# Row counts of the loads and products in a merged Fourier and score-maximum stage

**Profiler page.** One profiled execution on the slowest core, in us unless ns is written; L12 is line 12 of the kernel. 1 busy time (PEld: TensorE's weight loads), 2 busy tenths in 40 slices (PEclk: granted clock), 3 DMA queues, 4 the chain that ended last, 5 costly groups with the idle time before them and its releaser, 6 DMA issues. The chain is left out here.

```text
span 5560.4 us, 59472 instructions
## 1 busy us (share of the span) xinstructions
PE 4430.4 (80%) x19029; PEld 3132.4 (56%) x19029; DVE 2546.0 (46%) x3996; ACT 1791.9 (32%) x3689; POOL 928.5 (17%) x973
## 2 busy tenths in 40 slices
PE   6996689699997959965549999634578579999688
PEld 5885234366665848842016666434466567777476
DVE  4554557666664321035975445435533412222255
ACT  2221000388886222232105445312221111211255
POOL 0002000000000100000002122056600143333110
PEclk9998768699998979977558778767788589999799
DMA  3123100200002521134111110032144189999632
GB/s 111 62 69 76 50 28 17 47 23 23 23 23 76 178 99 64 56 95 124 34 43 41 22 36 7 7 93 79 58 163 141 38 324 367 367 367 363 231 114 99
DMA packets 247350, 589.56 MB, mean 106 GB/s; under 512 B 66881, under 2 KB 128519, under 8 KB 218315
## 3 DMA queue, kind: packets, MB, share of 16 engines
q1 hardware_dynamic: 194599, 313.01, 17.6%
q0 software_dynamic: 52656, 275.42, 14.0%
HBM read 458.76 MB, written 132.19 MB: 106 GB/s over the span
## 5 line engine op out<-in xcount | busy, mean ns | idle before, releaser
L999 DVE TENSOR_TENSOR C_el<-C_e,C_eh 128x512 fp32r<-128x512 f32 (+1 forms) x544 | 373.3, 691 | 254.3 <-ACT C_eh L1031 252.3
L642 DVE TENSOR_REDUCE B_mx<-B_ps 128x1 f32<-128x1024 f32 x256 | 299.7, 1219 | 166.3 <-PE B_ps L733 166.3
L1030 ACT ACTIVATE C_e<-C_psS 128x512 f32<-128x512 f32 (+1 forms) x544 | 326.9, 601 | 149.8 <-PE C_psS L1051 118.6
L1031 ACT ACTIVATE C_eh<-C_psS 128x512 fp32r<-128x512 f32 (+1 forms) x544 | 322.8, 593 | 0.0
L337 PE MATMUL A_psG<-A_wh,A_uh 128*128 128x512 f32 (+1 forms) x656 | 252.0, 384 | 22.6 <-DVE A_late L447 8.2
L2966 DVE COPY X_xT<-X_psT 128x512 f32<-128x512 f32 x64 | 44.2, 691 | 487.8 <-PE X_psT L2864 487.8
L833 PE MATMUL M_ps<-M_kb,M_qb 96*128 96x512 bf16 (+2 forms) x320 | 147.2, 555 | 149.0 <-DVE M_mx L859 78.8
L1050 PE MATMUL C_psS<-C_qs,C_kh 128*128 128x512 f32 (+1 forms) x544 | 220.6, 406 | 47.3 <-DVE C_qs L978 40.4
L338 PE MATMUL A_psG<-A_wl,A_uh 128*128 128x512 f32 (+1 forms) x656 | 248.5, 379 | 0.0
L339 PE MATMUL A_psG<-A_wh,A_ul 128*128 128x512 f32 (+1 forms) x656 | 248.4, 379 | 0.0
L2875 PE MATMUL X_psG<-X_wg,X_xT 128*128 128x256 f32 x1024 | 233.5, 381 | 5.6 <-DMA X_wu<-in_w_up_e,X_ix 5.4
(11 more groups left out here) (505 smaller groups left out, 10182.7 us busy)
## 6 DMA issues: line engine op xcount, KB each, us to landing
y<-X_y SPq DMA_DIRECT2D x64, 512.0 KB, 4.3
L_xs<-xm SPq DMA_DIRECT2D x64, 256.0 KB
A_late<-in_w_in SPq DMA_DIRECT2D x8, 1152.0 KB, 5.1
A_x<-in_x SPq DMA_DIRECT2D x16, 512.0 KB
gates<-A_late SPq DMA_DIRECT2D x16, 512.0 KB, 2.7
C_qq<-hT POOLq DMA_DIRECT2D x32, 256.0 KB
O_mixed<-attn SPq DMA_DIRECT2D x32, 256.0 KB, 3.6
O_gt<-gates SPq DMA_DIRECT2D x16, 512.0 KB, 4.7
```

Of the source, the lines that this page charges most:

```text
L642: nc.vector.reduce_max(mx[:, u // 2, u % 2:u % 2 + 1], ps[u % 2][:], AX_X).then_inc(m_done, 1)
L999: nc.vector.tensor_tensor(el[0:rows, slot], e[0:rows, slot], eh[0:rows, slot], ALU.subtract).then_inc(el_done, 1)
L1030: nc.scalar.activation(e[0:rows, slot], psS[slot][0:rows], ACT.Exp)
L1031: nc.scalar.activation(eh[0:rows, slot], psS[slot][0:rows], ACT.Exp).then_inc(e_done, 1)
```

**Timings so far.**

| | us |
|---|---|
| median of 3 runs | 5553.61 |
| lowest, highest | 5546.27, 5563.67 |
| the profiled execution | 5561.98 |
| its span | 5560.4 |
| PE busy | 4430.4 (80%) |
| DVE busy | 2546.0 (46%) |
| ACT busy | 1791.9 (32%) |
| POOL busy | 928.5 (17%) |

**Computes.**

```python
def fourier_branch(f_in, w_fmix, b_fmix):
    f = f_in.reshape(b, l, FOURIER_GROUPS, FOURIER_GROUP_DIM).astype(jnp.float32)
    fr = jnp.real(jnp.fft.fftn(f, axes=(1, 3), norm='ortho')).astype(f_in.dtype)
    out = jnp.einsum('blgc,gcd->blgd', fr, w_fmix) + b_fmix
...
def gqa_block(q_blk, k, v):
    s = jnp.einsum('bkgqd,bksd->bkgqs', q_blk, k).astype(jnp.float32) * (HEAD_DIM ** -0.5)
    p = jax.nn.softmax(s, axis=-1)
    return jnp.einsum('bkgqs,bksd->bkgqd', p.astype(v.dtype), v)
```

**Modification.** All loads and products of the Fourier part go over 128 rows (8 tiles of 128 and one of 9, filled up with zeros to 128). Queries and keys are stored twice, in rows 0 to 63 and 64 to 127, so that a score comes out doubled, and the factor behind the maximum is -0.5 instead of -1. The order of the loads changes: the keys of the first head group and the first query head come first, the second chunk's tables wait until the folding is done, and the later query heads are loaded during and after the folding. The Fourier work begins at unit 24 instead of 12.

```diff
-    JR = -(-(LF + 1) // JT)
-    LAST = LF + 1 - (JT - 1) * JR
+    LAST = LF + 1 - (JT - 1) * P
...
-    BEGIN = 12
+    BEGIN = 24
...
-        qb = st.sb("qb", [HD, NQ, S], BF16)
-        kb = st.sb("kb", [HD, NKV, L], BF16)
+        qb = st.sb("qb", [2 * HD, NQ, S], BF16)
+        kb = st.sb("kb", [2 * HD, NKV, L], BF16)
...
-                        whole = (JT - 1) * JR
-                        sp.dma_start(tab[0:JR, c % 2, t, 0:JT - 1], d[table][0:whole, at].rearrange("(j p) k -> p j k", p=JR)).then_inc(t_loaded[c], 16)
+                        whole = (JT - 1) * P
+                        sp.dma_start(tab[:, c % 2, t, 0:JT - 1], d[table][0:whole, at].rearrange("(j p) k -> p j k", p=P)).then_inc(t_loaded[c], 16)
                         sp.dma_start(tab[0:LAST, c % 2, t, JT - 1], d[table][whole:whole + LAST, at]).then_inc(t_loaded[c], 16)
...
-                    n = JR if j < JT - 1 else LAST
-                    sp.dma_start(f[0:n, j], d["fin"][j * JR:j * JR + n]).then_inc(f_loaded[j], 16)
+                    n = P if j < JT - 1 else LAST
+                    sp.dma_start(f[0:n, j], d["fin"][j * P:j * P + n]).then_inc(f_loaded[j], 16)
...
                 tables(0)
+                sp.wait_ge(folded, 2 * JT)
                 tables(1)
...
-                pool.dma_start(kb[:], d["hT"][NQ * HD:NH * HD].rearrange("(g c) s -> c g s", c=HD)).then_inc(k_loaded, 16)
-                for h in range(2):
-                    pool.dma_start(qb[:, h], d["hT"][h * HD:(h + 1) * HD, 0:S]).then_inc(q_loaded[h], 16)
+                def load_q(h):
+                    for a in range(2):
+                        pool.dma_start(qb[a * HD:(a + 1) * HD, h], d["hT"][h * HD:(h + 1) * HD, 0:S]).then_inc(q_loaded[h], 16)
+
+                for g in range(NKV):
+                    for a in range(2):
+                        pool.dma_start(kb[a * HD:(a + 1) * HD, g], d["hT"][(NQ + g) * HD:(NQ + g + 1) * HD]).then_inc(k_loaded[g], 16)
+                    if g == 0:
+                        load_q(0)
                 pool.wait_ge(i_loaded, 32)
+                pool.wait_ge(set_done, 1)
...
-                for h in range(2, NQ):
-                    pool.dma_start(qb[:, h], d["hT"][h * HD:(h + 1) * HD, 0:S]).then_inc(q_loaded[h], 16)
+                load_q(1)
...
                     nc.gpsimd.tensor_tensor(o[0:n, j], f[0:n, j], o[0:n, j], ALU.subtract).then_inc(folded, 1)
+                    if j == 3:
+                        load_q(2)
+                for h in range(3, NQ):
+                    load_q(h)
...
+                nc.vector.memset(tab[:, :, :, JT - 1], 0.0)
+                nc.vector.memset(e[:, JT - 1], 0.0)
+                nc.vector.memset(o[:, JT - 1], 0.0)
...
-                nc.vector.tensor_scalar(neg[:], neg[:], -1.0, None, ALU.mult).then_inc(n_step, 1)
+                nc.vector.tensor_scalar(neg[:], neg[:], -0.5, None, ALU.mult).then_inc(n_step, 1)
...
-                                    mm = nc.tensor.matmul(psG[h][:, 0:KC], src[0:n, j, h * P:(h + 1) * P],
-                                                          tab[0:n, c % 2, t, j], start=(j == 0), stop=(j == JT - 1))
+                                    mm = nc.tensor.matmul(psG[h][:, 0:KC], src[:, j, h * P:(h + 1) * P],
+                                                          tab[:, c % 2, t, j], start=(j == 0), stop=(j == JT - 1))
...
-                pe.wait_ge(k_loaded, 16)
...
-                        pe.wait_ge(q_loaded[h], 16)
+                        pe.wait_ge(k_loaded[h // (NQ // NKV)], 32)
+                        pe.wait_ge(q_loaded[h], 32)
```

More of the change, by code:

```diff
@@ L540, in stage_fourier_max @@
         stored = [st.sem(f"stored{k}") for k in range(2)]
-        k_loaded = st.sem("k_loaded")
+        k_loaded = [st.sem(f"k_loaded{g}") for g in range(NKV)]
         q_loaded = [st.sem(f"q_loaded{h}") for h in range(NQ)]
@@ L3322, in constants @@
     p = np.arange(P)[:, None]
-    c["fourier_back_in"] = np.minimum(L - 1, np.maximum(0, L - (115 * np.arange(LF // P + 1)[None, :] + p))).astype(np.int32)
+    c["fourier_back_in"] = np.minimum(L - 1, np.maximum(0, L - (P * np.arange(LF // P + 1)[None, :] + p))).astype(np.int32)
     c["fourier_back_out"] = np.maximum(0, L - META - (1 + p + np.array([[q * KC + s * P for q in range(NC) for s in range(3)]]))).astype(np.int32)
```

**Forecast.** Only the merged stage, 517 to 1020 us, was to change; neither engine is full there, and late tables, a stall and half clock lose time. 35 + 12 + 22 + 20 - 4 = 85 us, so 5554 - 85 = 5469 us, range 5425 to 5515.

**After the run.** New time over old: 0.9772, so faster.

| | before | after |
|---|---|---|
| median, us | 5555.43 (4 runs) | 5427.23 (4 runs) |
| lowest, highest | 5546.27, 5563.67 | 5423.41, 5436.16 |
| span of the profiled execution | 5560.4 | 5425.4 |
| merged stage in it, us | 513.05 to 1020.20 (507.2) | 511.35 to 879.37 (368.0) |

The ratio is 0.9772, with a 95% interval of 0.9752 to 0.9792. The spans differ by 135.0 us and the merged stage by 139.2 us, so the rest of the kernel differs by 4 us. The stage is counted from the issue of its first load to the issue of the first load of the stage behind it.

A forecast was written before the change was run, and what follows sets the result against it.

The forecast's parts named there:

- the slow loads: Merged stage: loads of 115 and 113 rows run on five and one of 16 DMA engines; 128 rows should use all.
- Fourier products start 35 us earlier: Front of the merged stage: with faster tables the Fourier products start at about 570 instead of 604.7, 35 us.
- Ten more units done ahead of them, 12 us: Front of the merged stage: 24 units instead of 14 done when Fourier products start, ten of 1.22 us, 12 us.
- The stall behind the third tables, 22 us: Merged stage: the third tables' load holds the store behind it, VectorE idles 21.69 us; faster tables remove it, 22 us.
- Half clock after the stall, 20 us, because the stall goes: After the stall TensorE stays at half clock to about 795 though busy, some 21 us; without the stall most goes.
- 128 rows cost no TensorE time: TensorE in the merged stage: a matmul's time goes by its columns, so products over 128 rows cost nothing more.
- The second copies delay the first score by 4 us: Start of the merged stage: second copies of queries and keys delay the first score by perhaps 4 us, sharing DMA engines.
- The strongest way to slower: Doubled loads and held-back tables start Fourier products later than 605 and stall the second chunk, longer half clock: 5580 us.

**Why the prediction held, and where its sum went wrong.**

The prediction was 5469 us, with a range of 5425 to 5515; the kernel took 5427.23 us (ratio 0.9772, 0.9752 to 0.9792). That is inside the range by only 2 us, less than the measurement's own interval, so that the range held is in part luck. The direction and the slow loads were right, but the gain was sized at 85 us and was 128, and the part on the clock rested on a wrong cause.

**The main cause.** Loads of 115 and 113 rows ran on few of the 16 DMA engines. The third tables went at a DMA share of 0.33 and then 0.07, and at 0.99 over 128 rows. With the change in place but the loads and products of the Fourier part put back to 115 rows, the kernel took 5498.05 us, ratio 0.9914, so this part is worth 0.9914 - 0.9772 = 0.0142 of the time, 79 us. With the order of the loads as before and the scores over 128 rows, the same step is again 0.9956 - 0.9816 = 0.0140, 78 us. In both pairs TensorE's pace and clock hardly differ, so it is the loads that make this gain. The Trainium skill says the same (DMA: Bandwidth & Descriptors, "Why a DMA increments its semaphore by 16 and not by 1"): a copy issued from SP uses the largest number of engines up to 16 that divides the slowest dimension on both of its sides. By that rule 115 rows get 5 engines, 113 get one and 128 get 16, and the trace agrees: 0.33 is 5.3 of 16, 0.07 is 1.1.

**The second cause, which the prediction did not have.** The score products ran over 64 rows and run over 128 now. With the scores of the changed kernel put back to 64 rows it took 5464.09 us (ratio 0.9847), so their rows are worth 0.0075 of the time, 42 us. "Busy at half clock" is the busy time of TensorE while Fourier products run, weighted in windows of 5 us by how far the granted clock was down. Five kernels with 128-row scores spent 6 to 19 us so, the three with 64-row scores 68 to 152. With 64 rows TensorE, once at half clock, could stay there for more than 50 us although it was busy without a gap (740 to 790 us before), though it also came back after some 13 us (605 to 618 us before); with 128 rows the clock was full again within about 5 to 10 us of working on scores and Fourier products together.

The mended loads alone bring less. With the old loads merely cut into 112 rows and the rest, in the kernel before, the late start and the stall were gone, but the kernel took 5519.90 us (ratio 0.9944): TensorE was busy at half clock for 152 us instead of 105. So the loads are worth 0.0056 of the time, 31 us, while scores go over 64 rows and Fourier products over 115, and 78 us while scores go over 128. Whether the scores' rows alone make this difference is not shown. The changed kernel with 64-row scores had Fourier products over 128 rows, only 68 us at half clock, and still a gain of 0.0153, 85 us; without the 24 us of the order of the loads (see below) some 61 us are left for its 128-row Fourier part, an estimate that takes the order to be worth the same there. So beside 64-row scores the Fourier products' own rows may matter to the clock as well. Put back one at a time, the Fourier part, the scores' rows and the order are worth 79, 42 and 24 us, 145 together against a gain of 128; each is good to about 11 us, so this sum alone does not show that they help each other.

The terms of the sum, one by one:

- *Fourier products start 35 us earlier.* It was 48 us: 91.7 us into the stage before, 43.7 after. The mechanism was right and the size too small.
- *Ten more units done ahead of them, 12 us.* Right by the order of units; what runs behind the last Fourier product took 66.9 us before and 49.8 after, 17 us less. With `BEGIN` and the order of the loads put back the kernel took 5452.19 us (ratio 0.9816), 24 us more than the change; these 12 us and a front that is 7 us later are in it.
- *The stall behind the third tables, 22 us.* Right: it fell from 21.69 to 2.14 us, 20 us.
- *Half clock after the stall, 20 us, because the stall goes.* The cause was wrong, and the term too small. The time busy at half clock fell from 105 to 11 us; 45% of it is lost (9.96 against 5.52 us for four units), so this is 42 us. Of the 105 us, 57 lie behind the stall, worth 25 us; the others, at 605 to 618, 690 to 715 and 845 to 882 us, were not in the sum. It did not follow from the stall: with the loads cut and the stall at 1.04 us, half clock lasted from about 679 to 753 us, with TensorE busy 10.00 of 10 us from 710 to 750. And with the stall at 25.59 us but scores over 128 rows, the clock was back 8 us after it. The pace at half clock, in the kernel before:

```profile
758.32 2.66 PE L698 MATMUL B_psG<-B_tab,B_e 115*128 115x344 f32 x4
...
768.28 2.66 PE L698 MATMUL B_psG<-B_tab,B_e 115*128 115x344 f32 x4
```

- *128 rows cost no TensorE time.* True, but half of the truth: they also save some. At full clock four units take 5.23 us instead of 5.52, which over 53 groups (266 Fourier steps, five to a group) is 0.3 x 53 = 16 us. It is the scores' rows that do it: the Fourier products at 115 rows beside 128-row scores kept 5.22 us, at 128 rows beside 64-row scores 5.52. The Trainium skill (TensorEngine Tiling (Array Packing), "Key Properties") says that changing the tiling mode drains the engine. That would fit a cost at each change between 64-row and taller products, if a 64-row product counts as another mode; no run here shows the mode or the drain by itself.
- *The second copies delay the first score by 4 us.* As a price of the copies this was right. In the new order of the loads the first score came 8.2 us into the stage with one copy and 11.8 with two; in the old order it was 11.3 and 15.4. The new order, with one key group and one head ahead of the rest, gave back what the copies cost, which the sum did not count: 11.8 after against 11.3 before is 0.5 us. The first scores of the kernel before, of the kernel after, and of the kernel after with one copy (the stages begin at 513.05, 511.35 and 513.30 us):

```profile
524.37 1.86 PE L733 MATMUL B_ps<-B_kb,B_qb 64*128 64x512 bf16 x4 [15.34 <-DMA B_qb<-hT]
...
523.12 1.49 PE L746 MATMUL B_ps<-B_kb,B_qb 128*128 128x512 bf16 x3 [15.80 <-DMA B_qb<-hT]
...
521.48 1.86 PE L746 MATMUL B_ps<-B_kb,B_qb 64*128 64x512 bf16 x4 [12.20 <-DMA B_qb<-hT]
```

  With the slow loads the copies may cost more: in the kernel before with only the scores changed, the Fourier products started 17 us later, and it gained no more than 23 us (5531.20 against 5554.49).

With these sizes the terms are 48 + 12 + 20 + 42 + 16 = 138 us, and the stage became 139.2 us shorter. The trace splits the same time into 48 us ahead of the first Fourier product, 74 from the first to the last (20, 42 and 16 make 78) and 17 behind the last (12), so single terms are good to a few microseconds.

The strongest way to slower that was named, products later than 605 us because of doubled and held-back loads, did happen where the loads stayed slow (108.3 us into the stage with the scores changed alone), and not with loads of 128 rows.

Why 64 rows keep the clock down, and yet let it stay full for stretches such as 625 to 690 us before, is open. The data in the rows is not the reason: with zeros in rows 64 to 127 of queries and keys the kernel took 5419.20 us (ratio 0.9750, 0.9722 to 0.9779) with 6 us at half clock. Whether the Fourier products' own rows, 115 or 128, matter to the clock beside 64-row scores is not shown; with 128-row scores either kept it.

**What to carry to other kernels.**

Look at the DMA share while one load is alone in flight: 0.07 or 0.3 said one or five engines of 16 here, and cutting the load at a multiple of 16 rows mends it without touching the layout. Where TensorE is busy without a gap at half clock, look at how many rows its products run over as well as for stalls; here rows of zeros were enough to fill them up. Try such parts together too, as one alone can show less than it is worth beside the others: 31 us for the loads here, against 78 with taller products.

**What was not expected of the hardware.**

- Products over 64 rows, interleaved with taller ones, left TensorE at half clock (1.2 GHz) for 50 us of unbroken work, 740 to 790 us in the kernel before; with the scores over 128 rows, zeros or not, it was back at 2.4 GHz some 5 to 10 us after a stall. The Trainium skill (TensorE: Matmul & The Clock Gate, "Part 1: The HAM clock gate") has the gate go by how busy TensorE has been; the trace of the kernel before agrees with it only in part, as half clock outlasted windows in which TensorE was busy 10.00 of 10 us.
- At full clock the same five Fourier products and eight score products take 5.52 us with 64-row scores and 5.22 to 5.23 with 128-row scores.
- After the change the clock rose to full in the front of the stage, at about 545 us, after 22 us of scores alone, and fell back to half at about 852 us, when scores alone ran again. No run explains why the same work did both.
